# Mixer head of a hybrid decoder layer: order of the first product, and low parts of the mixer weights on VectorE

## The chip, the cores and the metric

One core of a Trainium2 chip runs the whole layer in one launch. The metric is the device time of one execution in microseconds, as the median of several. Engines are called PE (TensorE), ACT (ScalarE), DVE (VectorE), POOL (GpSimd) and SP (SyncE, which issues most DMAs).

## The reference

Input x is 512 tokens by 1024 features, float32. With `rms_norm` as usual, the layer computes:

```
hn = rms_norm(h, ln_mix);  z = hn @ w_in          # 1024 -> 2560: rec_x | gate | q | k | v, 512 each
y_rec = rms_norm(rglru_mixer(rec_x, gate, ...))   # conv of width 4, sigmoid gates, linear scan, * gelu(gate)
y_att = diff_attention(q, k, v, cos, sin, ...)    # 4 heads, partial rotary, two softmaxes, causal
h = h + concat(y_rec, y_att) @ w_out              # 1024 -> 1024
h = h + moe_ffn(rms_norm(h, ln_moe))              # 64 experts, top 8, and a shared one
h = h + sigmoid(rms_norm(h, ln_ple) @ w_pg) * (p @ w_pp);  out = rms_norm(h, ln_f)
```

Everything up to the line with `w_out` is the mixer. Only its code is touched by the change.

## The kernel before

The products of the mixer split both operands into a high part (rounded to the fast float32r form) and a low part (what the rounding left), and add three products: high by low, high by high, low by high. So `split_products` (L1712 on) issues three matmuls for each block of 128 rows, on lines L1720 to L1722.

**Weights.** The mixer's weights come in seven chunks of 2 MB, each in four quarters of 512 KB: chunks 0, 1, 2 are the columns of q, k and v, chunks 3 and 4 those of rec_x and gate, chunks 5 and 6 the upper and lower half of `w_out`. SP loads a quarter to `wraw` as soon as the low part of the same quarter of the chunk before has been computed (`load_chunk`). ACT copies it to the high part `wh` (`split_hi`, L681), once PE has read that quarter of the chunk before (`quarter_read`). The low part `wl` is wraw minus wh (`split_lo`): POOL does quarters 0 and 2 (L1619), DVE quarters 1 and 3 (L1027). There is one buffer for each of wraw, wh and wl.

**Head.** For each of four tiles of 128 tokens: ACT sums squares of the tile (L663) and takes a root (L676), DVE scales the row (`row`, L1021), PE transposes it in two halves of four blocks (`row_T_`, L1702) to PSUM banks 0 to 3. ACT takes the high part of the first half (L686), DVE the high part of the second (L1034) and the low parts of both (L1035, L1037). All four tiles go through this before PE starts the first product; ACT splits the first quarter of chunk 0 ahead of its last tile work, and the others behind it. SP issues x tile by tile, then chunk 0, then the positions, then small columns. After the head DVE computes the rotary angles (L1056 to L1071), then the lambda of the attention and a softplus of the recurrence (L1074 to L1101, a chain of tiny operations), and only then starts on the products' results.

**Products and rotary.** Twelve units (q, k, v by four tiles) of 24 matmuls follow, in PSUM banks 0 and 1. ACT copies each out (L721), DVE applies the rotary factors (`rope`, L1113 to L1118), PE transposes q and k by heads (L1740), DVE copies that to SBUF (L1124). Chunk n+1 is split while the last unit of chunk n runs.

**Slots.** Then a hand-written order of nine slots k = 0 to 8 mixes attention and recurrence: in each, PE runs one unit of rec_x or gate (`z_unit(k)`), `pv` of two earlier attention steps (L1785), two gate matmuls (L1732), the scores of two steps (L1770) and transposes of their weights (L1778). DVE does the convolution (L1142 to L1146), the maxima (`smax`, L1155 to L1159), the weights (`combine`, L1164 to L1170) and the scan (L1216), and then in slots 4 to 7 the gelu polynomial (L1221, L1222), with `gated` (L1176, L1178) a slot later; ACT the copies, sigmoids, exponentials and roots. Chunk 4 is split at the start of slot 3 and chunk 5 at the start of slot 7, all four quarters in one piece on ACT, DVE and POOL. POOL also multiplies the input gate into the recurrence and squares y.

**Tail of the mixer.** Eight half units `rec_half` multiply y_rec with chunk 5 (L1720 on); DVE adds them to h (`rec_residual`, L1233) and splits the transposed attention output (L1249, L1250). Chunk 6 is split when the last `rec_half` has read chunk 5, and eight half units `mix_half` multiply y_att with it. Router, shared expert, 64 experts and the final part follow; they are the same in both kernels.

Of the kernel before, what the change touches and what calls it, by code (L numbers as in the profile page):

```python
# [16 lines left out]
P = 128  # L17
T = 512
# [55 lines left out]
def build_layer(nc, x, p, positions, ln_mix, w_in, conv_w, conv_b, w_a, b_a, w_i, b_i, rg_lambda,  # L74
# [3 lines left out]
    with ctx:  # L78
# [88 lines left out]
        rp = pre(4, 8, RH)  # L167
        ysq = MX[:, 2564:2564 + RC * T].rearrange("p (c t) -> p c t", c=RC)
# [123 lines left out]
        w_lo_v = sem("w_lo_v")  # L292
        w_lo_g = sem("w_lo_g")
# [11 lines left out]
        row_evac_a = sem("row_evac_a")  # L305
        row_evac_v = sem("row_evac_v")
# [125 lines left out]
        HALVES = 2  # L432
        SH_BANK = (5, 6, 7, 6)
# [20 lines left out]
        def quarter_read(eng, j, q):  # L454
# [3 lines left out]
            if q < 3:  # L458
                eng.wait_ge(w_read, 3 * (j - 1) + q + 1)
            elif j <= 5:  # L460
                eng.wait_ge(z_full, WIN_UNITS[j - 1])
            else:
                eng.wait_ge(rec_full, NT * HALVES)

# [40 lines left out]
        def _(eng):  # L505
            for t in range(NT):
                eng.dma_start(h[:, t, :], x_v[t]).then_inc(x_in[t], 16)

            def load_chunk(j):
# [6 lines left out]
            load_chunk(0)  # L516
# [8 lines left out]
            with nc.allow_non_contiguous_dma(reason="a number for each token"):  # L525
                eng.dma_start(posi[:, :], positions[0].rearrange("(t p) -> p t", p=P)).then_inc(positions_in, 16)
# [125 lines left out]
        def _(eng):  # L652
# [25 lines left out]
            def split_hi(j, q):  # L678
                eng.wait_ge(raw_in[q], 16 * (j + 1))
                quarter_read(eng, j, q)  # L680
                act.activation(wh[:, q, :], wraw[:, q, :], ACT.Copy).then_inc(w_hi, 1)  # L681

            def row_evac(n, t):

                eng.wait_ge(row_T, HALVES * (NT * n + t) + 1)
                act.activation((hT if n else ah)[:, 0:4, t * P:(t + 1) * P],  # L686
                               PS[:, (2 * t) % 4, :].rearrange("p (c n) -> p c n", n=P), ACT.Copy).then_inc(row_evac_a, 1)


            eng.wait_ge(consts, 1)  # L690
            sqrt_table()
            for t in range(NT):
                eng.wait_ge(x_in[t], 16)
                squares(0, t)
                root(0, t)
                if t:
                    row_evac(0, t - 1)
# [7 lines left out]
            eng.wait_ge(lam_v, 3)  # L705
            act.activation(lam[:, 2:4], lam[:, 0:2], ACT.Exp).then_inc(lam_a, 1)
            act.activation(spt[:, 1, :], spt[:, 0, :], ACT.Exp).then_inc(lam_a, 1)


            for n in range(3 * NT):  # L710
# [10 lines left out]
                act.activation(dst, PS[:, n % 2, :], ACT.Copy).then_inc(z_free, 1)  # L721

# [52 lines left out]
            for k in range(NSLOT + 1):  # L775
# [7 lines left out]
                if k in (RC - 1, 2 * RC - 1):  # L783
                    for q in range(4):
# [220 lines left out]
        def _(eng):  # L1005
# [18 lines left out]
            def split_lo(j):  # L1024
                for q in (1, 3):
                    eng.wait_ge(w_hi, 4 * j + q + 1)
                    v.tensor_tensor(wl[:, q, :], wraw[:, q, :], wh[:, q, :], ALU.subtract).then_inc(w_lo_v, 1)  # L1027

            def x_evac(t):

                tile = slice(t * P, (t + 1) * P)
                PSa, PSb = (PS[:, (2 * t + j) % 4, :].rearrange("p (c n) -> p c n", n=P) for j in range(2))
                eng.wait_ge(row_T, HALVES * t + 2)
# [1091 lines left out]
```

## Time and profile before

| | |
|---|---|
| time, median of 3 runs | 1104.61 us (1104.36 to 1105.97) |
| profiled execution, its own time | 1103.74 us |
| span of the profiled execution | 1102.1 us |
| PE busy | 1021.2 us, 93% |
| DVE busy | 818.7 us, 74% |
| ACT busy | 580.2 us, 53% |
| POOL busy | 191.8 us, 17% |
| chain that ended last | PE 77%, DVE 15%, ACT 4%, issue 2% |

An average over the span hides that the mixer (up to some 270 us) and the expert loop have different limits: in the page's slices PE is at 9 tenths in nearly all of the expert loop, and at 7 or less in several slices of the first quarter. Rows marked with "<-" give the engine's idle time ahead of an instruction and what ended it.

### The profile page before, as it was taken

The numbers are of one execution on the slowest core, as the hardware profiler recorded it, in microseconds if no ns is written. First come the engines' busy times: TensorE is split into PE (matmuls) and PEld (weight loads), VectorE is DVE, ScalarE is ACT, GpSimd is POOL, SyncE is SP. The second block draws the span as 40 slices with busy tenths as digits, with TensorE's granted clock in tenths as the row PEclk, the third lists the DMA queues.
The fourth block names the chain that finished last, engine by engine and source line by source line (L and its number), as shares of the span: only waits on it lengthen the run. The fifth ranks groups of instructions, "written<-read, shape, count | busy, mean of one in ns | idle before, by whom it ended". The sixth has DMA issues, their size and how long they took to land.

```text
span 1102.1 us, 14854 instructions
## 1 busy us (share of the span) xinstructions
PE 1021.2 (93%) x4502; PEld 734.6 (67%) x4503; DVE 818.7 (74%) x1364; ACT 580.2 (53%) x809; POOL 191.8 (17%) x173
## 2 busy tenths in 40 slices
PE   4999787699988999999999999999999999999796
PEld 3787455577535777777777777777677777766385
DVE  6644887664577787877878878878787787767797
ACT  5223876511124655655665665565565566555556
POOL 3111120310000211221221221221122123111000
PEclk8999988799998999999999999999999999999998
DMA  7332020232307899999999998998898899998771
GB/s 210 106 111 77 1 77 0 95 154 101 128 23 271 317 358 360 361 369 358 365 363 354 359 350 348 350 356 334 338 357 333 336 363 364 386 407 316 305 309 77
DMA packets 69521, 290.60 MB, mean 264 GB/s; under 512 B 22384, under 2 KB 22896, under 8 KB 43376
## 3 DMA queue, kind: packets, MB, share of 16 engines
q1 hardware_dynamic: 50192, 255.54, 60.7%
q0 software_dynamic: 19008, 33.60, 8.1%
q10 hardware_dynamic: 288, 1.05, 0.3%
q8 instruction: 18, 0.29, 0.1%
q14 instruction: 15, 0.12, 0.0%
HBM read 286.97 MB, written 38.80 MB: 296 GB/s over the span
## 4 chain that ended last, share of the span: by engine, by line
PE 77%; DVE 15%; ACT 4%; issue 2%; DMA 1%; POOL 0%; SPq 0%; POOLq 0%; ACTq 0%; DVEq 0%
PE PS L1986 21%; PE PS L1964 11%; PE PS L1966 11%; PE PS L1965 11%; PE PS L1951 5%; PE PS L1720 3%; PE PS L1721 3%; PE PS L1722 3%; PE PS L1974 2%; DVE wl L1027 2%; DVE h L1521 1%; DVE h L1520 1%; PE PS L1861 1%; PE PS L1926 1%; DVE mx L1156 1%
## 5 line engine op out<-in xcount | busy, mean ns | idle before, releaser
L1332 DVE TENSOR_TENSOR ul<-RU,uh 128x2048 fp32r<-128x2048 f32 x132 | 296.6, 2289 | 46.7 <-ACT uh L853 46.7
L853 ACT ACTIVATE uh<-RU 128x2048 fp32r<-128x2048 f32 x132 | 246.2, 1926 | 3.8 <-issue 3.8
L1986 PE MATMUL PS<-WD,WK 128*128 128x512 f32 x528 | 239.1, 596 | 2.7 <-issue 2.2
L1964 PE MATMUL PS<-ul,xgh 128*128 128x512 f32 x528 | 213.6, 404 | 0.0
L1966 PE MATMUL PS<-uh,xgl 128*128 128x512 f32 x528 | 207.6, 393 | 0.0
L1965 PE MATMUL PS<-uh,xgh 128*128 128x512 f32 x528 | 206.5, 391 | 0.0
L1986 PEld LDWEIGHTS PS<-WD,WK 128*128 128x128 f32 x528 | 100.5, 191 | 104.1 <-issue 98.4
L1651 POOL DMA_INDIRECT routed<-WK,ixd x66 | 68.0, 1030 | 522.5 <-DVE WK L1348 493.3
L841 ACT ACTIVATE xgh<-PS 128x512 fp32r<-128x512 f32 x132 | 71.7, 595 | 95.3 <-PE PS L1951 95.3
L1348 DVE TENSOR_SCALAR WK<-PS,wgt 128x512 f32<-128x512 f32 x66 | 49.6, 751 | 91.1 <-PE PS L1986 91.1
L1966 PEld LDWEIGHTS PS<-uh,xgl 128*128 128x128 f32 x528 | 99.7, 189 | 22.2
L1965 PEld LDWEIGHTS PS<-uh,xgh 128*128 128x128 f32 x528 | 100.1, 190 | 19.3
L1964 PEld LDWEIGHTS PS<-ul,xgh 128*128 128x128 f32 x528 | 100.5, 190 | 18.4
L889 ACT ACTIVATE WK<-PS,wgt 128x512 f32<-128x512 f32 x66 | 45.4, 687 | 92.5 <-PE PS L1986 92.5
L1951 PEld LDWEIGHTS PS<-ident,WK 128*128 128x128 f32 x528 | 68.6, 190 | 33.4 <-issue 30.6
L1325 DVE TENSOR_TENSOR xgl<-PS,xgh 128x512 fp32r<-128x512 f32 x132 | 84.4, 681 | 1.2 <-ACT xgh L841 1.0
L1643 POOL DMA_INDIRECT WK<-hf_rows,ixg x66 | 68.2, 1033 | 93.5 <-issue 60.0
L875 ACT ACTIVATE WK<-PS 128x256 f32<-128x256 f32 x66 | 25.3, 383 | 92.3 <-PE PS L1966 92.3
L1951 PE MATMUL PS<-ident,WK 128*128 128x128 f32 x528 | 69.4, 275 | 1.6 <-DVE xtab L1480 0.8
L1720 PE MATMUL PS<-wl,ah 128*128 128x512 f32 x160 | 65.7, 411 | 5.5 <-POOL wl L1619 3.0
L1721 PE MATMUL PS<-wh,ah 128*128 128x512 f32 x160 | 63.8, 398 | 0.0
L1722 PE MATMUL PS<-wh,al 128*128 128x512 f32 x160 | 63.6, 397 | 0.0
(271 smaller groups left out, 1356.9 us busy)
## 6 DMA issues: line engine op xcount, KB each, us to landing
RU<-in_w_dram SPq DMA_DIRECT2D x132, 1024.0 KB, 7.7
WD<-in_w_dram SPq DMA_DIRECT2D x66, 1024.0 KB, 11.6
TL<-routed SPq DMA_DIRECT2D x16, 1024.0 KB, 12.6
wraw<-in_w_in_dram SPq DMA_DIRECT2D x20, 512.0 KB, 4.7
wraw<-in_w_out_dram SPq DMA_DIRECT2D x8, 512.0 KB, 4.9
TL<-in_w_ple_gate_dram SPq DMA_DIRECT2D x2, 2048.0 KB, 10.5
h<-in_x_dram SPq DMA_DIRECT2D x4, 512.0 KB, 6.7
swu<-in_ws_dram SPq DMA_DIRECT2D x2, 1024.0 KB, 5.9
```

The costliest lines, as they stand in the source:

```text
L841: act.activation(xgh[:, s % 2, 4 * j:4 * j + 4, :], PS[:, 2 + j, :].rearrange("p (c n) -> p c n", n=P), ACT.Copy).then_inc(tx_evac, 1)
L853: act.activation(up_half(uh[w][:, :], g), up_half(RU[:, w, :], g), ACT.Copy).then_inc(up_hi, 1)
L1325: v.tensor_tensor(xgl[:, s % 2, 4 * j:4 * j + 4, :], PS[:, 2 + j, :].rearrange("p (c n) -> p c n", n=P), xgh[:, s % 2, 4 * j:4 * j + 4, :] ...
L1332: v.tensor_tensor(up_half(ul[w][:, :], g), up_half(RU[:, w, :], g), up_half(uh[w][:, :], g), ALU.subtract).then_inc(up_lo, 1)
L1720: pe.matmul(PS[:, bank, :], ahi, blo, start=(q == 0 and n == 0), stop=False)
L1721: pe.matmul(PS[:, bank, :], ahi, bhi, start=False, stop=False)
L1722: mm = pe.matmul(PS[:, bank, :], alo, bhi, start=False, stop=end)
L1951: mm = pe.transpose(PS[:, 2 + j, c * P:(c + 1) * P], xg[:, s % 2, :].rearrange("p (q c) -> p c q", c=KC)[:, 4 * j + c, :], ident[:, :])
L1964: pe.matmul(up_bank(s % 2), xh, up_cols(ul[w][:, :], c), start=(c == 0), stop=False)
L1965: pe.matmul(up_bank(s % 2), xh, up_cols(uh[w][:, :], c), start=False, stop=False)
L1966: mm = pe.matmul(up_bank(s % 2), xl, up_cols(uh[w][:, :], c), start=False, stop=(c == KC - 1))
L1986: mm = pe.matmul(PS[:, 6 + n, :], hTe[:, s % 2, c, :], wdn[w][:, c, n * BANK:(n + 1) * BANK], start=(c == 0), stop=(c == FC - 1))
```

## The change

- Head: SP issues the positions first, then x tiles 0 and 1, quarters 0 and 1 of chunk 0, x tile 2, quarters 2 and 3, x tile 3. PE transposes tiles 0 and 1 only, then starts the first unit (tile 0); tile 2 is transposed behind it and tile 3 behind the second unit. A unit of q waits only for its own tile. The transposes go to PSUM banks 4 to 7, a bank being free when DVE has taken its low part. ACT takes all high parts of x, DVE all low parts.
- ACT and DVE take the tiles and the quarters of chunk 0 in a written order: norms of tiles 0 and 1, high and low parts of tile 0, quarters 0 and 1, norm of tile 2, quarters 2 and 3, tile 1, norm of tile 3, rotary angles. The high and low parts of tiles 2 and 3 move into the loop over the units, and lambda and softplus behind the rotary of unit 1.
- Low parts of the weights: all 28 quarters on DVE, none on POOL. One semaphore `w_lo` counts them, in order.
- Chunk 4's quarters are spread over slot 3 instead of standing at its start; chunk 5's stand at the end of slot 7.
- Chunk 6: quarters 0 to 2 get high and low parts in buffers of their own (the memory of qT, kT and v, free when the last `pv` is done), so their split waits for `att_pv` and not for the reads of chunk 5. DVE computes their low parts ahead of `rec_residual(2)`, that of quarter 3 behind `rec_residual(6)`.

The core of the diff (buffers, SP's order, the order of the head, of unit loop, slots and tail on each engine):

```
+            WS = after_attention.enter_context(nc.sbuf_tensor("WS", [P, 10240], F32R))
+        last_hi = [WS[:, a:a + 2 * BANK] for a in (0, H * T, 8192)] + [wh[:, 3, :]]
+        last_lo = [WS[:, a + 2 * BANK:a + 4 * BANK] for a in (0, H * T, 8192)] + [wl[:, 3, :]]
...
-            if q < 3:
+            if j == 6 and q < 3:
+                eng.wait_ge(att_pv, NS)
+            elif q < 3:
                 eng.wait_ge(w_read, 3 * (j - 1) + q + 1)
...
-                        eng.wait_ge((w_lo_g, w_lo_v)[q % 2], 2 * (j - 1) + q // 2 + 1)
+                        eng.wait_ge(w_lo, 4 * (j - 1) + q + 1)
...
-            load_chunk(0)
+            load_x(0)
+            load_x(1)
+            load_chunk(0, (0, 1))
+            load_x(2)
+            load_chunk(0, (2, 3))
+            load_x(3)
...
+            x_norm(0)
+            x_norm(1)
+            x_hi(0)
             split_hi(0, 0)
-            row_evac(0, NT - 1)
-            for q in range(1, 4):
-                split_hi(0, q)
-
+            split_hi(0, 1)
+            x_norm(2)
+            split_hi(0, 2)
+            split_hi(0, 3)
+            x_hi(1)
+            x_norm(3)
...
                 act.activation(dst, PS[:, n % 2, :], ACT.Copy).then_inc(z_free, 1)
+                if n < 2:
+                    x_hi(n + 2)
+                if n == 1:
+                    eng.wait_ge(lam_v, 3)
...
-                if k in (RC - 1, 2 * RC - 1):
-                    for q in range(4):
-                        split_hi(4 + k // RC, q)
                 if k < 2 * RC:
                     evac_z(k)
+                if k == RC - 1:
+                    split_hi(4, 0)
...
+                if k == RC - 1:
+                    split_hi(4, 1)
                 if 1 <= k <= RC:
                     gates(k - 1)
+                if k == RC - 1:
+                    split_hi(4, 2)
+                    split_hi(4, 3)
...
+                if k == 2 * RC - 1:
+                    for q in range(4):
+                        split_hi(5, q)
...
+            x_row(0)
+            x_row(1)
+            x_lo_(0)
+            split_lo(0, (0, 1))
+            x_row(2)
+            split_lo(0, (2, 3))
+            x_lo_(1)
+            x_row(3)
...
                 if n % NT == NT - 1:
                     split_lo(n // NT + 1)
+                if n < 2:
+                    x_lo_(n + 2)
                 if n < 2 * NT:
                     rope(n)
                 if n:
                     evac_qk(n - 1)
+                if n == 1:
+                    small_terms()
...
-                if k in (RC - 1, 2 * RC - 1):
-                    split_lo(4 + k // RC)
                 if k < RC:
                     conv(k)
+                if k == RC - 1:
+                    split_lo(4, (0,))
...
+            split_lo(6, range(3))
             for u in range(2, 6):
                 rec_residual(u)
...
             rec_residual(6)
-            split_lo(6)
+            split_lo(6, (3,))
             rec_residual(7)
...
-                    b = (2 * t + j) % 4
-                    if t >= 2:
-                        eng.wait_ge((row_evac_a, row_evac_v)[j], NT * n + t - 1)
+                    b = (2 * t + j) % 4 + (0 if n else X_BANK)
+                    if t >= 2 and n == 0:
+                        eng.wait_ge(row_lo, HALVES * (t - 2) + j + 1)
...
+            x_T(0)
+            x_T(1)
...
+                if j == 0:
+                    eng.wait_ge(row_lo, HALVES * (t + 1))
...
+                if n < 2:
+                    x_T(n + 2)
```

The other three quarters of chunk 4 on DVE stand behind the scaling of the gate, behind `combine` and behind the scan of slot 3; the four of chunk 5 behind the gelu polynomial of slot 7. POOL loses every `split_lo`. `x_T(t)` is the wait for the scaled row and `row_T_`; `x_hi(t)` and `x_lo_(t)` are two operations each, one for a half; `x_row(t)` is the mean square and the scaling; `small_terms()` is lambda and softplus as before.

## Rows read from the trace of the kernel before

**Rows 1.** Stretches: length, busy PE, PEld, DVE, ACT, POOL; granted clock, DMA share, GB/s.

```profile
0.00:14.50 14.50, 3.70 (x16) 3.16 (x17) 6.11 (x13) 7.02 (x14) 3.70 (x18) 1.00 0.87 307
...
22.90:26.40 3.50, 3.25 (x7) 2.17 (x8) 3.50 (x2) 1.79 (x2) 2.02 (x1) 0.50 0.68 156
...
30.55:102.30 71.75, 69.97 (x323) 56.82 (x321) 31.75 (x88) 20.63 (x27) 16.33 (x6) 1.00 0.28 91
...
251.20:1102.10 850.90, 820.47 (x3600) 579.74 (x3598) 654.36 (x1034) 459.07 (x558) 137.92 (x133) 0.99 0.81 315
```

**Rows 2.** Timeline of the head: start, duration, engine, line, tiles.

```profile
5.97 1.06 ACT L663 ACTIVATE WK<-h 128x1024 f32<-128x1024 f32 x1 [3.24 <-DMA h<-in_x_dram]
...
9.21 3.70 PE L1702 MATMUL PS<-ident,WK 128*128 128x128 f32 x16 [9.21 <-DVE WK L1021]
...
22.16 0.68 DVE L1037 TENSOR_TENSOR al<-PS,ah 128x512 fp32r<-128x512 f32 x1
...
22.94 0.77 PE L1720 MATMUL PS<-wl,ah 128*128 128x512 f32 x1 [2.15 <-DVE al L1037]
```

**Rows 3.** Durations of the splits in ns, min/median/max, one line each.

```profile
L1027 DVE TENSOR_TENSOR wl<-wraw,wh x14: 1212/2792/3380, 22.8 to 246.3; 128x1024 fp32r<-128x1024 f32 x14
...
L1619 POOL TENSOR_TENSOR wl<-wraw,wh x14: 2372/3031/3352, 18.8 to 245.2; 128x1024 fp32r<-128x1024 f32 x14
...
L681 ACT ACTIVATE wh<-wraw x28: 1039/1048/1063, 17.6 to 244.6; 128x1024 fp32r<-128x1024 f32 x28
```

**Rows 4.** Timeline, ACT's copies of units 4, 8, 9 and 10.

```profile
55.92 0.60 ACT L721 ACTIVATE MX<-PS 128x512 f32<-128x512 f32 x1 [4.38 <-PE PS L1722]
...
79.65 0.60 ACT L721 ACTIVATE WK<-PS 128x512 f32<-128x512 f32 x1 [4.39 <-PE PS L1722]
...
85.56 0.60 ACT L721 ACTIVATE WK<-PS 128x512 f32<-128x512 f32 x1 [5.31 <-PE PS L1722]
...
91.00 0.60 ACT L721 ACTIVATE WK<-PS 128x512 f32<-128x512 f32 x1 [4.84 <-PE PS L1722]
```

**Rows 5.** Groups by line and form, DVE, 0 to 60 us: busy us, mean ns.

```profile
L1021 DVE SCALAR_TENSOR_TENSOR WK<-h,rstd,gain 128x1024 f32<-128x1024 f32 x4 | 5.1, 1286 | 0.1
```

**Rows 6.** The positions: SP's issue, and the DMA view's us to landing.

```profile
5.14 0.60 SPq L526 DMA_DIRECT2D posi<-in_positions_dram  x1
...
posi<-in_positions_dram SPq DMA_DIRECT2D x1, 2.0 KB, 11.1
```

**Rows 7.** Timeline: DVE's first angle, lambda and rotary operations.

```profile
27.06 0.16 DVE L1056 CAST posf<-posi 128x4 f32<-128x4 int32 x1
...
29.75 0.22 DVE L1076 CUSTOM_DVE_ANT_0 ljunk<-lqk 128x64 f32<-128x64 f32 x1
...
36.76 0.22 DVE L1113 TENSOR_TENSOR MX<-MX,cs 128x64 f32<-128x64 f32 x1
```

**Rows 8.** Timeline of slots 3 and 4.

```profile
136.02 6.59 DVE L1027 TENSOR_TENSOR wl<-wraw,wh 128x1024 fp32r<-128x1024 f32 x2
...
152.75 1.68 PE L1785 MATMUL PS<-WK 128*128 128x128 f32 x8 [3.47 <-ACT WK L763]
...
155.74 1.23 DVE L1216 TENSOR_TENSOR_SCAN WK<-MX 128x512 f32<-128x512 f32 x1
...
161.20 0.58 ACT L754 ACTIVATE WK<-PS,nmx 128x384 f32<-128x384 f32 x1
```

**Rows 9.** Timeline of slot 7 on DVE.

```profile
196.02 0.69 DVE L1178 SCALAR_TENSOR_TENSOR WK<-MX,WK 128x512 f32<-128x512 f32 x1
...
202.12 0.42 DVE L1155 TENSOR_TENSOR PS<-PS,cmask 128x256 f32<-128x256 f32 x1
...
203.04 1.39 DVE L1159 TENSOR_SCALAR nmx<-mx 128x2 f32<-128x2 f32 x1
```

**Rows 10.** Timeline of PE at the first half unit of chunk 6.

```profile
245.44 0.47 PE L1720 MATMUL PS<-wl,ah 128*128 128x512 f32 x1 [1.72 <-POOL wl L1619]
...
249.74 0.50 PE L1720 MATMUL PS<-wl,ah 128*128 128x512 f32 x1
```

More of the change, by code:

```diff
@@ L120, in build_layer @@
         uh, ul = (uh0, uh1), (ul0, ul1)
+        with ExitStack() as after_attention:
+            WS = after_attention.enter_context(nc.sbuf_tensor("WS", [P, 10240], F32R))
         with ExitStack() as not_in_loop:
@@ L505, in _, with load_x, load_chunk @@
         def _(eng):
-            for t in range(NT):
+            with nc.allow_non_contiguous_dma(reason="a number for each token"):
+                eng.dma_start(posi[:, :], positions[0].rearrange("(t p) -> p t", p=P)).then_inc(positions_in, 16)
+            def load_x(t):
                 eng.dma_start(h[:, t, :], x_v[t]).then_inc(x_in[t], 16)
-            def load_chunk(j):
-                for q in range(4):
+            def load_chunk(j, quarters=range(4)):
+                for q in quarters:
                     if j:
-                        eng.wait_ge((w_lo_g, w_lo_v)[q % 2], 2 * (j - 1) + q // 2 + 1)
+                        eng.wait_ge(w_lo, 4 * (j - 1) + q + 1)
                     dst = wraw[:, q, :].rearrange("p (c n) -> p c n", n=BANK) if j < 5 else wraw[:, q, :]
                     eng.dma_start(dst, quarter(j, q)).then_inc(raw_in[q], 16)
-            load_chunk(0)
+            load_x(0)
[4 more added lines that the diff above has]
+            load_x(3)
             def small(dst, src):
@@ L680, in split_hi, with x_hi, x_norm @@
                 quarter_read(eng, j, q)
-                act.activation(wh[:, q, :], wraw[:, q, :], ACT.Copy).then_inc(w_hi, 1)
+                act.activation(split_parts(j, q)[0], wraw[:, q, :], ACT.Copy).then_inc(w_hi, 1)
             def row_evac(n, t):
                 eng.wait_ge(row_T, HALVES * (NT * n + t) + 1)
[L686 to L692, printed above, removed]
+                act.activation(hT[:, 0:4, t * P:(t + 1) * P],
+                               PS[:, (2 * t) % 4, :].rearrange("p (c n) -> p c n", n=P), ACT.Copy).then_inc(row_half0, 1)
+            def x_hi(t):
+                for j, half_done in enumerate((row_half0, row_half1)):
+                    eng.wait_ge(row_T, HALVES * t + j + 1)
+                    act.activation(ah[:, 4 * j:4 * j + 4, t * P:(t + 1) * P],
+                                   PS[:, X_BANK + (2 * t + j) % 4, :].rearrange("p (c n) -> p c n", n=P), ACT.Copy).then_inc(half_done, 1)
+            def x_norm(t):
                 eng.wait_ge(x_in[t], 16)
@@ L1022, in row, with split_lo, x_lo_, x_row @@
                                               in1=gain_f if n == 3 else gain[:, :], op0=ALU.mult, op1=ALU.mult)
[L1024 to L1025 removed]
+            def split_lo(j, quarters=range(4)):
+                for q in quarters:
+                    hi, lo = split_parts(j, q)
                     eng.wait_ge(w_hi, 4 * j + q + 1)
[L1027 to L1033, printed above, removed]
[L1034 to L1037 removed]
+                    v.tensor_tensor(lo, wraw[:, q, :], hi, ALU.subtract).then_inc(w_lo, 1)
+            def x_lo_(t):
+                for j, half_done in enumerate((row_half0, row_half1)):
+                    eng.wait_ge(half_done, t + 1)
+                    v.tensor_tensor(al[:, 4 * j:4 * j + 4, t * P:(t + 1) * P],
+                                    PS[:, X_BANK + (2 * t + j) % 4, :].rearrange("p (c n) -> p c n", n=P),
+                                    ah[:, 4 * j:4 * j + 4, t * P:(t + 1) * P], ALU.subtract).then_inc(row_lo, 1)
+            def x_row(t):
+                mean_square(0, t)
+                row(0, t, rowbuf[:, t, :]).then_inc(row_done, 1)
             def row_evac(n, t):
```

121 lines of the change are left out of this document (53 added, 68 removed).

## The prediction

> **What bounds the kernel now.** I read the busy times by stretch first, then the timeline of each engine in the mixer, the durations of the splits, and the chain of waits. From 251.2 on PE is busy 820.47 of 850.90 us and nothing of the change touches that part [rows 1]; I carry it over as it is, only shifted. So the question is how much earlier the first `mix_half` ends. Before it there are four places. (a) The head: PE has only the 16 and 16 transposes to do until 22.94, when the low part of the last tile ends its wait (22.16 + 0.68) [rows 2]. (b) The twelve units: PE is busy 69.97 of 71.75 us [rows 1], so here time is only shifted; one unit takes 91.00 - 85.56 = 5.44 us, with the q or k transposes 85.56 - 79.65 = 5.91 [rows 4]. (c) The slots, a ping-pong of ACT, DVE and PE, in which the splits of chunks 4 and 5 stand as blocks. (d) The change from chunk 5 to chunk 6, where PE waits [rows 10].
>
> **Price of a low part.** On DVE it takes between 1.21 and 3.38 us, on POOL 2.37 to 3.35 [rows 3]. The long ones on DVE lie beside POOL's. With POOL out of it I take 1.21 for each, and keep 2.8 (the median) as the other end. Then all four quarters cost DVE 4.85 us, where the two in slot 3 alone took 6.59 [rows 8]. A high part is 1.05 [rows 3].
>
> **Head, worked forward.** The positions go first and cost SP's queue 0.60 us [rows 6], so x tile 0, and with it the first transposes, come at 9.21 + 0.64 = 9.85, and 16 of them end at 13.55 [rows 2]. I assume the data in time: tile 0 was used at 5.97 [rows 2], and 307 GB/s over 14.5 us [rows 1] are 4.45 MB, in the some 11.6 us since the first byte, so a piece of 512 KB follows the one before in an estimated 1.4 us and the last, x tile 3, is there before 17. ACT: high parts of tile 0 to 12.4, quarters 0 and 1 to 14.4, squares of tile 2 (1.06 and some 0.2 for the sum [rows 2]) to 15.6. DVE: row 1 to 11.5, low parts of tile 0 (0.68 each [rows 2]) to 13.2, quarter 0 from 13.5 to 14.8, quarter 1 to 16.0, then the row of tile 2 (its root in between, 1.29 for the row [rows 5]) to 17.9, quarters 2 and 3 to 19.1 and 20.3, tile 1's low parts to 21.7, the row of tile 3 to 23.6, and the angles (29.75 - 27.06 = 2.7 [rows 7]) to 26.4. PE starts unit 0 at 14.8. A quarter of a unit is 5.44 / 4 = 1.36 at full clock and twice that at the 0.50 that was granted there before [rows 1]. Unit 0 is then bound by its last quarter, ready at 20.3: it ends at 22.0 (at half clock in the end, 23.1). Tile 2 is transposed to 23, unit 1 ends at 28.5, tile 3 to 29.4.
> Here a new wait shows. Unit 0's result is copied only after the Sin at 26.5, tile 2's high parts follow on ACT, its low parts on DVE to 29.4, then `rope(0)` of about 1.05 us; so the q transposes behind tile 3's have to wait until 30.5, PE idles 1.1. Units 2 and 3 run to 36.5 and 42.5. DVE does tile 3's low parts, `rope(1)`, and then the 7.0 us of lambda and softplus (36.76 - 29.75 [rows 7]) to 40.6, `rope(2)` and the copy to 42.3, quarter 0 of chunk 1 to 43.5: a stall of 0.6. Unit 4 ends at 49.1. It was copied at 55.92 [rows 4], so it ended at 55.8. The head gives **6.7 us**. In the later chunk changes PE's small gaps on POOL's slow quarters go; of the 1.78 us idle in the stretch [rows 1] I count 0.3. Sum 7.0. Ends: 5.0 (half clock through unit 0, and unit 2 held 0.9 longer) and 8.0 (no stall at units 2 and 4).
>
> **Slot 3.** Chunk 4's block goes away, and the four quarters stand between DVE's other work. Before, DVE's block ended at 142.6 and the scan of the slot at 156.97 [rows 8], 14.35 of other work. Now that work starts at 136.0, and with 4.85 of splits the last quarter is ready at 136.0 + 14.35 + 4.85 = 155.2, or 153.5 if the part of that work that was stretched by POOL or waited for ACT's root shrinks. PE's unit 4 needs it for its last quarter: 154.9 to 156.6, and 1.4 more at half clock, as PE has idled between quarters. Before, unit 4 was long done and `pv` started at 152.75, held by ACT [rows 8]; now it starts behind the unit. From it to the exponentials at 161.20 there were 8.45 us of `pv`, gates, sigmoids and table loads [rows 8]. The gates need unit 4's copy either way, so part of this overlaps. All of it in series would be 154.9 + 8.45 - 161.20 = +2.1 us, with half clock +3.6; with the overlap about 0. The spread takes a block of 6.6 us from DVE and hands nearly all of it back as a wait of PE. I take a **loss of 1.5**, ends 0 and 4.
>
> **End of slot 7.** Chunk 5's block leaves the front: DVE is free at 196.7, and the maxima start there and not at 202.12, 5.4 earlier; one tiny operation that took 1.39 beside POOL [rows 9] gives 1.2 more. Behind the polynomial 4.85 are added, with a wait of some 0.4 for ACT's first high part, and `gated(3)` stands behind them. Net gain 5.4 + 1.2 - 4.85 - 0.4 = **1.4**, ends 0 and 2.5. ACT's four high parts (4.2 us) end 2 us before DVE's low parts, so they are hidden.
>
> **Chunk 6.** The first `mix_half` waited from 243.72 to 245.44, and its fourth quarter began at 249.74 [rows 10], ending with it at about 250.6. Now three quarters are ready: ACT's high parts follow the root of the attention norm at 226.8, DVE's low parts (3.65 us) stand ahead of `rec_residual(2)`, where PE still has four half units (2.72 each) and DVE waits for them anyway; that cover costs nothing unless DVE comes more than 3 us late to the transposed output. Their loads (issued when chunk 5's low parts are done, before 210) have landed. Quarter 3 still needs the last read of chunk 5 at 243.7: high part to 244.8, low part to 246.05, its three matmuls (0.68) to 246.75. Gain 250.6 - 246.75 = **3.85**, ends 2.5 and 4.3 (no wait at all: 243.72 + 2.72).
>
> **Sum** against the profiled execution: 1103.74 - 7.0 + 1.5 - 1.4 - 3.85 = 1093.0. Its own time lay 0.87 below the median of 1104.61, so 1093.9 for the median.
>
> **A rule against the order.** The positions landed 11.1 us after their issue, behind 4 MB of x and weights [rows 6]; now x stands behind them. In the sum they cost their issue alone. The Trainium skill ("DMA: Bandwidth & Descriptors", sections "Queues, rings and completion order" and "Rules for kernel authors") says that each DMA engine consumes a queue's descriptors in ring order and that a transfer whose last dimension is not contiguous becomes one descriptor for each element. By that rule the 512 elements are ahead of tile 0, and what they need of the engines' time is added; this case's trace shows only the 11.1 us, most of which is the queue before them. It is the second rival.
>
> **Rivals.**
> 1. *The low part on VectorE does not cost 1.21.* If the long durations are DVE's own and not POOL's doing, each costs 2.8, 1.6 more. On the path are four in the head, four in slot 3, four in slot 7 and one at chunk 6: 13 x 1.6 = 20.7 us more, 1093.9 + 20.7 = 1114.6, slower than before. It decides from 0.85 us more each (2.06). For it: the median of fourteen. Against it: the shortest of the same line, 1.21, where POOL was through, and that DVE's tiny operation in rows 9 was stretched too. 0.03.
> 2. *The positions hold x.* If tile 0 comes up to 11.1 us later, the head's 7.0 becomes a loss of 4, and 1093.9 + 11.1 = 1105.0, no change. Against it: 2 KB, and they landed late because of what was ahead. A delay of 2 us would give 1096. 0.04 for no change.
> 3. *The slots give back more.* The spread quarters make PE late in slot 3 at half clock (+4), the head's new waits cost 2 more, slot 7 nothing: 1093.9 + 2.5 + 2 + 1.4 = 1099.8. For it: every one of these waits is a chain of three engines. 0.23.
> 4. *The forecast*, 1090.5 to 1097: 0.70.
>
> **Range and chances.** A measurement of this kernel tells about 0.2%, 2.2 us, from no change. Case 4 and most of case 3 are faster: faster 0.93; case 2 at its end is the same: 0.04; case 1 is slower: 0.03. The range takes case 4 and two thirds of case 3: 1090 to 1099.
>
> **What would show it.** In the changed profile: low parts of 1.2 us in all 28 rows (else rival 1); first squares within 1 us of 6.6 (else rival 2); unit 0 started near 15 and ended near 22, unit 4's copy near 49; the first copy of the slots 7 us earlier; in slot 3 PE waiting for DVE's fourth quarter; the maxima of slot 7 directly behind `gated(2)`; the first `mix_half` without a wait at its start and ended 10 to 11 us earlier; the expert loop at the same length. What would make it wrong: a loss in slot 3 beyond 4 us, or x late.

## The result, and the profile after

| | before | after |
|---|---|---|
| time, median | 1104.48 us (4 runs, 1104.32 to 1105.97) | 1088.97 us (4 runs, 1087.24 to 1092.96) |
| ratio | | 0.9866, interval 0.984 to 0.9892 |
| profiled execution, its own time | 1103.74 us | 1087.24 us |
| its span | 1102.1 us | 1085.6 us |

The kernel became 15.5 us faster. The sign was forecast; the time, 1093.9 with a range from 1090, was not: 1088.97 lies 1.0 us below the range.

Page of the kernel after: busy times (PE's 1021.2 and POOL's 191.8 us of before are down), then busy tenths of PE and its granted clock in 40 slices of 27 us.

```profile
PE 1015.3 (94%) x4502; PEld 731.6 (67%) x4503; DVE 810.6 (75%) x1374; ACT 582.3 (54%) x813; POOL 151.9 (14%) x159
...
PE   5999677799988999999999999999999999999796
...
PEclk9999988699998999999999999999999999999999
```

The stretches of [rows 1] in the kernel after, where they now lie (length, then busy PE, PEld, DVE, ACT, POOL, granted clock, DMA share, GB/s):

```profile
0.00:14.50 14.50, 3.44 (x16) 3.10 (x17) 7.92 (x28) 7.26 (x13) 3.72 (x18) 1.00 0.88 316
14.50:21.70 7.20, 5.84 (x24) 4.54 (x25) 6.59 (x12) 5.50 (x11) 0.00 (x0) 1.00 0.55 53
21.70:93.00 71.30, 71.30 (x339) 59.03 (x339) 35.48 (x105) 24.30 (x34) 0.00 (x0) 1.00 0.37 119
...
236.60:1085.60 849.00, 820.22 (x3603) 578.51 (x3601) 654.63 (x1034) 459.26 (x558) 138.33 (x133) 0.99 0.82 315
```

From 21.7 to 93.0 PE doesn't idle at all, where it had idled 1.78 us of [rows 1]. The last line is the part behind the mixer: PE is busy 820.22 us there, 820.47 before.

The head, timeline of the kernel after (answers to [rows 2, 4, 6 and 7]). Columns: start, duration, engine, line, tiles; the last line shown is the copy of unit 4:

```profile
0.79 0.45 SPq L516 DMA_DIRECT2D posi<-in_positions_dram  x1
...
5.18 0.17 DVE L1083 CAST posf<-posi 128x4 f32<-128x4 int32 x1 [5.05 <-DMA posi<-in_positions_dram]
...
6.48 1.06 ACT L678 ACTIVATE WK<-h 128x1024 f32<-128x1024 f32 x1 [3.72 <-DMA h<-in_x_dram]
...
9.94 3.44 PE L1740 MATMUL PS<-ident,WK 128*128 128x128 f32 x16 [9.94 <-DVE WK L1055]
...
14.87 0.47 PE L1759 MATMUL PS<-wl,ah 128*128 128x512 f32 x1 [1.49 <-DVE wl L1062]
...
18.86 0.50 PE L1759 MATMUL PS<-wl,ah 128*128 128x512 f32 x1 [0.99 <-DVE wl L1062]
...
22.75 0.26 ACT L728 ACTIVATE cs<-ang 128x64 f32<-128x64 f32 x1
...
47.07 0.60 ACT L742 ACTIVATE MX<-PS 128x512 f32<-128x512 f32 x1 [4.45 <-PE PS L1761]
```

The durations of the low parts, min/median/max in ns (answers to [rows 3]; the second line is the three quarters in the new buffers):

```profile
L1062 DVE TENSOR_TENSOR wl<-wraw,wh x25: 1199/1219/1226, 13.5 to 234.5; 128x1024 fp32r<-128x1024 f32 x25
L1062 DVE TENSOR_TENSOR WS<-wraw,WS x3: 1218/1219/1219, 218.8 to 221.1; 128x1024 fp32r<-128x1024 f32 x3
```

DVE's row at 5.18 shows an error of mine, in the section on the change and in the prediction: the rotary angles don't stand behind tile 3's row. They stand ahead of the first row and begin at 5.18, while DVE waits for x anyway.

Slots 3 and 7, the sums of squares and chunk 6 in the kernel after (answers to [rows 8 to 10]):

```profile
130.74 0.47 PE L1759 MATMUL PS<-al,wh 128*128 128x512 f32 x1 [2.40 <-DVE wl L1062]
...
135.23 0.50 PE L1759 MATMUL PS<-al,wh 128*128 128x512 f32 x1 [2.86 <-DVE wl L1062]
...
143.56 0.51 PE L1759 MATMUL PS<-al,wh 128*128 128x512 f32 x1 [1.50 <-DVE wl L1062]
...
145.93 1.88 PE L1771 MATMUL PS<-MX 128*128 128x512 f32 x4
...
151.37 0.58 ACT L781 ACTIVATE WK<-PS,nmx 128x384 f32<-128x384 f32 x1
...
185.86 0.69 DVE L1217 SCALAR_TENSOR_TENSOR WK<-MX,WK 128x512 f32<-128x512 f32 x1
186.47 0.42 DVE L1194 TENSOR_TENSOR PS<-PS,cmask 128x256 f32<-128x256 f32 x1
...
187.39 0.30 DVE L1198 TENSOR_SCALAR nmx<-mx 128x2 f32<-128x2 f32 x1
...
192.52 4.62 DVE L1062 TENSOR_TENSOR wl<-wraw,wh 128x1024 fp32r<-128x1024 f32 x4
...
197.78 0.69 DVE L1217 SCALAR_TENSOR_TENSOR WK<-MX,WK 128x512 f32<-128x512 f32 x1
...
200.46 6.93 PE L1868 MATMUL PS<-ones,MX 128*128 128x1 f32 x32
...
235.78 0.50 PE L1759 MATMUL PS<-wl,ah 128*128 128x512 f32 x1 [0.43 <-DVE wl L1062]
```

In slot 3 PE now waits for DVE ahead of each quarter of its unit (2.40, 2.86, 1.48 and 1.50 us). In slot 7 the maxima follow `gated(2)` at once; the tiny operation of 1.39 us is 0.30. At chunk 6 one wait of 0.43 is left of those in [rows 10].

The account of the two profiled executions, each step as the gain in the time of one milestone over the milestone ahead of it:

| stretch | before | after | gain | predicted |
|---|---|---|---|---|
| start to copy of unit 4 | 55.92 | 47.07 | 8.85 | 6.7 |
| to the first copy of the slots | 102.45 | 93.00 | 0.60 | 0.3 |
| to the second scan | 134.88 | 125.43 | 0 | 0 |
| slots 3 and 4, to the exponentials | 161.20 | 151.37 | 0.38 | -1.5 |
| slots 5 and 6, to `gated(2)` | 196.02 | 185.86 | 0.33 | 0 |
| slot 7, to `gated(3)` | 209.85 | 197.78 | 1.91 | 1.4 |
| to the first `rec_half` | 217.63 | 207.25 | -1.69 | 0 |
| to the second half unit of chunk 6 | 250.53 | 236.59 | 3.56 | 3.85 |
| mixer | | | 13.94 | 10.75 |
| the rest, to the end of the span | 1102.1 | 1085.6 | 2.56 | 0 |

### The profile page after: what moved, and what is told of

It reads as the page before. It is cut to its first block, busy times and chain, and to the rows that moved or that the text cites. A ratio compares the mean times of both kernels' runs of the same rounds, so it can differ in the third digit from the quotient of the medians.

```text
span 1085.6 us, 14856 instructions
## 1 busy us (share of the span) xinstructions
PE 1015.3 (94%) x4502; PEld 731.6 (67%) x4503; DVE 810.6 (75%) x1374; ACT 582.3 (54%) x813; POOL 151.9 (14%) x159
## 4 chain that ended last, share of the span: by engine, by line
PE 77%; DVE 14%; ACT 4%; DMA 3%; issue 2%; DVEq 0%; SPq 0%; ACTq 0%
PE PS L2029 19%; PE PS L2007 10%; PE PS L2009 10%; PE PS L2008 10%; PE PS L1994 5%; PE PS L1759 4%; PE PS L1760 4%; PE PS L1761 4%; PE PS L2017 2%; DVE ul L1380 2%; PE PS L2097 1%; DVE wl L1062 1%; DMA TL<-in_w_ple_gate_dram 1%; DMA RU<-in_w_dram 1%; PE PS L1904 1%
## 5 line engine op out<-in xcount | busy, mean ns | idle before, releaser
L2008 PEld LDWEIGHTS PS<-uh,xgh 128*128 128x128 f32 x528 | 100.0, 189 | 19.3
L2007 PEld LDWEIGHTS PS<-ul,xgh 128*128 128x128 f32 x528 | 100.4, 190 | 18.5
L1759 PE MATMUL PS<-wl,ah 128*128 128x512 f32 x136 | 55.2, 406 | 2.9 <-DVE wl L1062 2.9
L1760 PE MATMUL PS<-wh,ah 128*128 128x512 f32 x136 | 53.7, 395 | 0.0
L1761 PE MATMUL PS<-wh,al 128*128 128x512 f32 x136 | 53.7, 395 | 0.0
## 6 DMA issues: line engine op xcount, KB each, us to landing
WD<-in_w_dram SPq DMA_DIRECT2D x66, 1024.0 KB, 12.3
TL<-in_w_ple_gate_dram SPq DMA_DIRECT2D x2, 2048.0 KB, 12.3
```

The lines of the kernel that those rows point to most:

```text
L1759: pe.matmul(PS[:, bank, :], ahi, blo, start=(q == 0 and n == 0), stop=False)
L1760: pe.matmul(PS[:, bank, :], ahi, bhi, start=False, stop=False)
L1761: mm = pe.matmul(PS[:, bank, :], alo, bhi, start=False, stop=end)
L2007: pe.matmul(up_bank(s % 2), xh, up_cols(ul[w][:, :], c), start=(c == 0), stop=False)
L2008: pe.matmul(up_bank(s % 2), xh, up_cols(uh[w][:, :], c), start=False, stop=False)
```

## The experiments

Each variant is made from the kernel after, unless it says otherwise. All ratios are to the kernel before. "Rest" is the time from the first store of rows behind the mixer to the store of the output; the code of that part is the same in all.

**The kernel after once more**, a control.

> The changed kernel again, unaltered. Both theories expect the mixer as in its first trace: ACT's copy of unit 4 at 47.1, of the first slot at 93.0, the last quarter of the first mix_half at 235.8 us. For the whole I expect 1087 to 1093 us. If the 2.5 us that the profiled run gained behind the expert loop is the change's doing, it comes again beside a span near 1085.6; if it is a difference between executions (mine), it comes and goes while the mixer stands still.

Measured: 1091.78 us (1087.98 to 1097.94), 0.9888 (0.9841 to 0.9935). The store behind the mixer came at 246.77, and at 243.40 in the first trace: the same code has 3.4 us more of mixer. I had expected the mixer to stand still, and it did not. Slots 3 and 4 took 27.87 us where they took 25.94. The windows of both, first trace and then this one:

```profile
133.00:142.00 9.00, 5.29 (x12) 3.24 (x12) 7.95 (x16) 7.09 (x16) 0.00 (x0) 0.66 0.38 124
142.00:150.00 8.00, 6.50 (x34) 4.16 (x34) 2.74 (x4) 4.68 (x12) 0.00 (x0) 0.96 0.21 66
```

```profile
133.00:142.00 9.00, 4.78 (x12) 3.12 (x12) 7.96 (x16) 7.44 (x16) 0.00 (x0) 0.69 0.39 139
142.00:150.00 8.00, 6.49 (x17) 4.55 (x17) 1.86 (x2) 3.04 (x9) 0.00 (x0) 0.50 0.18 68
```

The granted clock from 142 to 150 is 0.96 in one and 0.50 in the other, and the four gate matmuls behind unit 4 take 1.88 us (first trace, 145.93) and 2.74:

```profile
148.34 2.74 PE L1771 MATMUL PS<-MX 128*128 128x512 f32 x4
...
153.66 0.58 ACT L781 ACTIVATE WK<-PS,nmx 128x384 f32<-128x384 f32 x1 [0.55 <-DVE nmx L1198]
```

So against 26.32 before, slots 3 and 4 lose 1.55 us in this execution, and gain 0.38 in the other. Five more traces below have these slots as they are here; over all seven they take 25.94 (twice), 26.61, 27.20, 27.21, 27.22 and 27.87 us. The forecast loss of 1.5 is the worst of these outcomes. The Trainium skill ("TensorE: Matmul & The Clock Gate", Part 1, "What's actually happening") says, of the slow matmuls at a kernel's start, that their number differs from run to run of the same kernel. These two traces differ so in the middle of the kernel, by 1.9 us.

The rest differs too: 831.2 us here, 827.0 in the first trace. 2.94 us of it is one wait of PE, to which the profile gives no releaser. By the code PE waits there for the down weights of an expert, and the load of these (SP's line below, 19.2 us from issue to landing) landed at 972.98, 0.09 us before PE went on:

```profile
953.75 1.20 SPq L601 DMA_DIRECT2D WD<-in_w_dram  x1
...
973.07 1.19 PE L2029 MATMUL PS<-WD,WK 128*128 128x512 f32 x1 [2.94 <-issue]
```

In all fourteen traces this matmul starts 0.09 us behind the landing. The load took 16.4 us in the first trace of the kernel after, where PE idled 0.06 us, and 18.5 before, where it idled 2.23.

**The kernel before once more.** Here is its own spread.

> The kernel before once more, for a second trace of it. In one trace of the changed kernel the first store of the transposed rows, just behind the mixer, is issued at 243.40 us and in another at 246.77, as PE was granted full clock in slot 3 in the one and half clock in the other. The question is whether the kernel before varies too. Theory (its PE finishes the first unit of chunk 4 long before DVE needs it, so its slot 3 doesn't hang on the clock there): that store within 1 us of 257.32, first scan to exponentials of step 8 within 0.5 us of 26.32. Rival (every kernel's mixer varies by 2 to 3 us from one execution to the next, whatever its order): 254 to 260, slot 3 off by over 1 us.

Measured: 1104.32 (1100.36 to 1106.85), 0.9998 (0.998 to 1.0016). The store came at 258.10 (257.32 in the first trace), slots 3 and 4 took 26.31 (26.32). The theory holds: it is the spread order that hangs on the granted clock. Elsewhere its stages do vary, by about 1 us: slots 5 and 6 took 33.83 us, 34.82 in the first, sums of squares to first `rec_half` 5.98, 4.97 in the first, and the half units of chunk 5 another 0.6 more. At the store these leave 0.8.

**Angles behind tile 3's row**, as I had wrongly said of the change: the block with `inv` moves from ahead of `x_row(0)` to behind `x_row(3)`.

> The changed kernel, with the rotary angles on DVE behind the row of tile 3, where my prediction had them, and not ahead of the first row. Theory: the 2.1 us by which the head beat my working are this misplacement. Then Sin comes near 26 instead of 22.75, rope(0) near 29.6, PE waits some 0.7 us at the first q transposes, lambda and softplus end 3 to 3.5 later, and unit 4 is copied at 48.3 to 49.3 instead of 47.07; whole +1.2 to +2.2 us. Rival: PE is the bound from unit 0 on and the place is without effect: unit 4 copied at 47.1 to 47.6.

Measured: 1093.45 (1087.46 to 1095.63), 0.9911 (0.9891 to 0.9932). Unit 4 was copied at 47.46; in the two traces of the kernel after, at 47.07 and 47.43. The angles' place is worth nothing that these traces tell apart, so my first explanation of the head's surplus fell. But this trace is the head that I had worked out, and can be held against the working. Its `rope(0)` and the wait in front of the q transposes:

```profile
25.64 0.19 DVE L1107 TENSOR_SCALAR ang<-ang 128x64 f32<-128x64 f32 x1
...
27.20 1.29 DVE L1067 TENSOR_TENSOR al<-PS,ah 128x512 fp32r<-128x512 f32 x2 [1.37 <-ACT ah L707]
...
29.48 0.66 PE L1780 MATMUL PS<-ident,MX 128*128 128x128 f32 x4 [0.18 <-DVE MX L1154]
```

I had the q transposes at 30.5 with 1.1 us of idle PE, they came at 29.48 with 0.18: a step of DVE or ACT was rounded up in each line of the chain (tile 3's row to 23.6 for 23.05, the Sin to 26.5 for 25.9, the low parts to 29.4 for 28.4). The stall of 0.6 at unit 4 never came, as lambda and softplus took 6.2 us (32.15 to 38.37 in the kernel after) and not 7.0. With some 0.2 of rounding in units 2 and 3, that is the working's end of unit 4, 49.1, less the 47.26 here: 1.84.

**All tiles first** in the head, with the rest of the change kept: SP's loads, ACT, DVE and PE take the four tiles ahead of chunk 0, as in the kernel before (`load_x(0..3)`, then `load_chunk(0)`; `x_T(0..3)` ahead of the first unit).

> The changed kernel with the old order of the head: x tiles 0 to 3 before chunk 0 on SP, all four tiles scaled, transposed and split before the first unit, ACT with all high and DVE with all low parts; angles ahead of the rows and all low parts of the weights on DVE stay. Theory: the interleaving is worth most of the 8.85 us by which unit 4's copy came earlier: unit 0 starts at 22 to 23.5 and unit 4 is copied at 53.5 to 55.5, whole +6.5 to +8.5 us. Rival: the angles ahead of the rows and the cheaper low parts do it, unit 4 at 50 or earlier.

Measured: 1097.16 (1091.43 to 1101.13), 0.9933 (0.9909 to 0.9957); first copy of the slots at 100.32, 7.3 us later than in the kernel after. The start of the first product:

```profile
23.72 0.76 PE L1755 MATMUL PS<-wl,ah 128*128 128x512 f32 x1 [2.64 <-DVE wl L1058]
```

The interleaving gives 7.0 to 7.3 us (against 93.36 and 93.00 in the two traces of the kernel after) of the 9.45 that the head and units gained.

**Vector engine only**: the kernel before, whose DVE takes all four low parts of a chunk, in the old places.

```diff
-                for q in (1, 3):
+                for q in range(4):
...
-                    g.tensor_tensor(wl[:, q, :], wraw[:, q, :], wh[:, q, :], ALU.subtract).then_inc(w_lo_g, 1)
```

> The kernel before with one part of the change: DVE computes all four low parts of each chunk, in one piece at the old places; POOL computes none. Order of the head, slots and chunk 6 as before. It asks how much of the gain comes from POOL's silence alone. Theory A (what costs time is DVE standing still beside POOL: in the kernel with quarters 0 and 2 back on POOL two rotary operations of 0.22 us took 2.19 and 2.26 us at the first change of chunk, and PE waited 2.53 us): the first product still starts near 23 us, the rotary operations are 0.22 us everywhere, unit 4 is copied 1 to 2 us earlier than 55.92, slots 3 and 7 give 1.5 to 2 us each (6.6 us of block become 4.9), chunk 6 about 1; in all 4 to 7 us, 1097.5 to 1100.5. Rival B (the gain needs the new order; a low part more on DVE is on the path, as DVE does four where it did two): within 2 us of the kernel before, 1102.5 to 1106.5.

Measured: 1099.52 (1095.88 to 1101.44), 0.9943 (0.9925 to 0.9961): 5.7 us of gain from this alone; theory A's sum holds. In the trace the mixer is 3.7 us shorter (the store at 253.61, 257.32 before), and the rest 2.7. The places don't all hold: unit 4 was copied at 56.09 and not earlier. PE's wait ahead of its q transposes fell from 1.57 to 0.48 us, but the first product started at 24.13, 1.2 later than before, as PE now waited 3.33 us for DVE's first low part. The gain lies in slots 3 and 4 (24.36 us for 26.32), in slot 7 (12.50 for 13.83) and in chunk 6. Four low parts in one piece take DVE no longer than four single ones, and less than its two had taken in [rows 8]:

```profile
135.60 4.60 DVE L1026 TENSOR_TENSOR wl<-wraw,wh 128x1024 fp32r<-128x1024 f32 x4
```

**Quarters 0 and 2 back on POOL**, everything else of the change kept (POOL's `split_lo` and its semaphore as before).

> The changed kernel with its new order and buffers, but POOL does the low parts of quarters 0 and 2 again (28 quarters, 14 and 14). Theory: DVE's rows of this line go back from 1.21 to 2.2 to 3.4 us, and the path loses 1 to 2.5 us in the head (unit 4 copied at 48 to 49.5), 1 to 2 in slot 3, 1 to 2 at the end of slot 7, nothing at chunk 6: whole +3 to +6 us. Rival: POOL's half is as good as DVE's second half, since two engines share the quarters: within 1 us of the changed kernel, at slots and head alike.

Measured: 1101.25 (1099.24 to 1103.8), 0.9973 (0.996 to 0.9986). I had expected a loss of 3 to 6 us against the kernel after, and it is 12.3 against its first median, 9.5 against that of the control: the new order is worth little with POOL at work. 6.7 us of it are there when unit 4 is copied (53.79 for 47.07), where I had expected 1 to 2.5. This trace shows one of the reasons. Three engines at the first change of chunk, DVE, POOL and PE:

```profile
41.12 2.19 DVE L1151 TENSOR_TENSOR MX<-MX,cs 128x64 f32<-128x64 f32 x1
43.23 0.21 DVE L1152 TENSOR_TENSOR MX<-MX,cs 128x64 f32<-128x64 f32 x1
...
43.75 2.26 DVE L1155 TENSOR_TENSOR MX<-MX 128x64 f32<-128x64 f32 x1
...
40.82 2.40 POOL L1671 TENSOR_TENSOR wl<-wraw,wh 128x1024 fp32r<-128x1024 f32 x1 [19.65 <-ACT wh L697]
...
43.54 2.38 POOL L1671 TENSOR_TENSOR wl<-wraw,wh 128x1024 fp32r<-128x1024 f32 x1 [0.32 <-ACT wh L697]
...
46.20 1.12 PE L1795 MATMUL PS<-ident,MX 128*128 128x128 f32 x4 [2.53 <-DVE MX L1156]
```

Two rotary operations, of 0.22 us elsewhere, begin while POOL computes a low part and end with it (41.12 + 2.19 = 43.31; POOL's 40.82 + 2.40 = 43.22). The operation between the two low parts takes 0.21. Then PE waits 2.53 us and goes on with transposes of 1.12 in place of 0.60. The Trainium skill ("SBUF — State Buffer", "SBUF: two separate sides") says that a VectorE operation with two SBUF inputs and a GpSimd one that reads SBUF exclude each other, the first having the shared ports for its whole length. Here the waiting time agrees with it, to 0.1 us.

**Chunk 4 as one block** at the front of slot 3, on ACT and DVE (`split_hi(4, q)` for all q ahead of `evac_z(3)`, `split_lo(4)` ahead of `conv(3)`).

> The changed kernel, with the split of chunk 4 in one piece at the start of slot 3 as before, but all low parts on DVE. From the scan at the end of slot 2 (start 125.43) to the first exponentials of slot 4 (151.37) the changed kernel takes 25.94 us, the kernel before took 134.88 to 161.20 = 26.32. Theory: the block on DVE alone costs 4.9 instead of 6.6, and then no quarter comes late, so the block takes 24.5 to 25.0 and is 1 to 1.5 us faster; spreading only hands the time back as PE's wait. Rival: the spread is what holds the slot down, and the block takes 27 to 29.

Measured: 1087.31 (1084.93 to 1091.16), 0.9842 (0.9823 to 0.9861). Its block of low parts, and the exponentials:

```profile
126.81 4.60 DVE L1058 TENSOR_TENSOR wl<-wraw,wh 128x1024 fp32r<-128x1024 f32 x4
...
149.84 0.58 ACT L781 ACTIVATE WK<-PS,nmx 128x384 f32<-128x384 f32 x1
```

Slots 3 and 4 took 24.17 us (from the second scan at 125.67), against 25.94 to 27.87, on average 26.9, in the seven traces that have the spread order and low parts on DVE alone. The two kernels with this block further down took 24.07 and 24.06. In these slots the spread costs: with POOL silent the block is 4.60 us, and unit 4 runs without waits and at full clock (granted 1.00 from 133 to 142, where the first trace of the spread order had 0.66). In the whole time this is not clear of the spread of executions: the intervals of both kernels overlap, and here slots 5 and 6 took 35.26 us for 34.49, so that the store behind the mixer came at 242.96, only 0.4 earlier than in the first trace of the kernel after.

**Chunk 5 at the front of slot 7** (`split_lo(5)` ahead of `smax(14)`, ACT's likewise).

> The changed kernel, with the split of chunk 5 in one piece at the start of slot 7 as before, but all low parts on DVE. From gated(2) (185.86) to gated(3) (197.78) the changed kernel takes 11.92 us, the kernel before took 196.02 to 209.85 = 13.83. Theory: most of these 1.9 us come from the cheaper low parts and not from the place, since the block is serial on DVE in either place: 12.0 to 13.0 here. Rival: the place gives it: 13.5 or more.

Measured: 1092.22 (1091.71 to 1094.09), 0.9897 (0.9879 to 0.9915). `gated(2)` to `gated(3)` took 12.50 us, 11.92 in the kernel after and 13.83 before. Of slot 7's gain of 1.9, 0.6 is the place and 1.3 POOL's silence.

**Chunk 6 without its own buffers**, split behind the last `rec_half` as before, but on DVE alone.

> The changed kernel, with chunk 6 split into the one pair of buffers again, on ACT as PE releases the quarters of chunk 5 and on DVE behind rec_residual(6), all four on DVE. From the start of the last rec_half's last quarter to the first quarter of the second mix_half the kernel before took 250.53 - 242.88 = 7.65 us, the changed one 236.59 - 232.47 = 4.12. Theory: the separate buffers give the larger part: 6.0 to 6.6 here, whole +2 to +2.5 us. Rival: the cheaper low parts give it all and the buffers nothing: 4.1 to 5.

Measured: 1095.21 (1094.08 to 1096.82), 0.9922 (0.9905 to 0.9939). From the start of the last `rec_half` to the second half unit of chunk 6: 9.69 us before (in both traces), 8.26 here, 6.16 in the kernel after. Of 3.53 us, the buffers give 2.10 and POOL's silence 1.43. The quantity that I had given, from the last quarter of the last `rec_half`, was 6.23 for an expected 6.0 to 6.6. The whole time is 3.4 us above the control's, for an expected 2 to 2.5; its trace is 0.6 us late at unit 4 already (48.06 for 47.43), ahead of anything that this edit touches. Two of this kernel's waits:

```profile
236.95 0.47 PE L1756 MATMUL PS<-wl,ah 128*128 128x512 f32 x1 [1.27 <-DVE wl L1060]
...
239.13 0.50 PE L1756 MATMUL PS<-wl,ah 128*128 128x512 f32 x1 [0.16 <-DVE wl L1060]
```

**Matmuls that keep the clock.** In slot 5 PE waits 5.88 us for ACT, and unit 6 then starts at half clock; in slot 8 it waits 5.54, and the sums of squares and the first `rec_half` run at a granted 0.50. Five float32 matmuls of 128x512 that nobody reads go ahead of the transposes of slot 5, three ahead of those of slot 8.

> The changed kernel with extra float32 matmuls of 128x512 on PE, whose results are overwritten, while it waits in front of the transposes: five in slot 5, three in slot 8. In the changed kernel's two traces the clock granted behind those waits is 0.50, unit 6 starts at it (some 2.2 us lost), the sums of squares take 6.9 us and the first rec_half starts at it (some 1.9). Theory: the slow clock after PE's waits is what these stages cost: unit 6 takes 5.5 us from start to end, the sums 3.5 to 4.5, and the whole gets 4 to 7.5 us faster. Rival: the stages wait for ACT and DVE and the clock is without effect, or the extra matmuls come in the way: 0 to 5 us slower.

Measured: 1090.52 (1087.37 to 1091.59), 0.9879 (0.9855 to 0.9904). Slot 5, PE in the kernel after and then in this one:

```profile
165.67 1.51 PE L1821 MATMUL PS<-ident,WK 128*128 128x128 f32 x6 [5.88 <-ACT ojunk L798]
```

```profile
161.28 4.56 PE L1851 MATMUL PS<-WK,ident 128*128 128x512 f32 x10
...
167.23 0.94 PE L1821 MATMUL PS<-ident,WK 128*128 128x128 f32 x6 [1.39 <-ACT ojunk L798]
```

The same transposes take 0.94 us for 1.51, and `gated(1)` to `gated(2)` 10.84 for 12.80 (13.58 in the second trace of the kernel after). Slot 8: no gain; the three ended at 195.4, PE idled 3.95 us behind them, and the granted clock of 200 to 210 was 0.50. The expected 4 to 7.5 us did not come: the whole time is 1.3 us below the control's, and 1.6 above the first median of the kernel after.

**The block of chunk 4 with five such matmuls in slot 5.**

> The changed kernel with two edits: chunk 4 split as one block at the front of slot 3 on ACT and DVE, and five float32 matmuls of 128x512 whose result nobody reads, on PE ahead of the transposes of slot 5, where it waits 5.9 us for ACT. Theory: the two gains add, as they lie in different slots: first scan to exponentials of step 8 in 24 to 24.7 us (25.9 or 27.9 in the changed kernel), gated(1) to gated(2) in 10.8 (12.8). In all 3.5 to 5 us below the changed kernel: 1084 to 1087. Rival: the gain in slot 3 was the granted clock of one execution; then slot 3 takes 26 to 28 again and the kernel is at 1086.5 to 1090.

Measured: 1087.84 (1084.54 to 1090.78), 0.9837 (0.9811 to 0.9862). The two gains stand in the trace (24.07 us and 10.85), and the store behind the mixer comes at 240.64, 2.8 before the kernel after. In the whole time most of it is not to be seen: 1087.84 lies above the expected 1084 to 1087 and in the rival's range, though the rival's 26 to 28 us for the slots did not come. The rest was 831.5 us in this trace, 827.0 in the kernel after's first.

**The same and seven in slot 8.**

> The same with seven such matmuls in slot 8 too (three were too few: PE idled 4 us behind them and the clock fell), ending at about 197 to 199, just ahead of the last transposes. Theory C (the clock is lost in the idle time ahead of them): granted clock 1.00 through the 64 small products of the sums of squares, which take 3.5 to 4.5 us in place of 6.8 to 6.9, and at the first rec_half; 4 to 5 us below the kernel without them: 1080 to 1083. Rival D (those small products load weights and stream one column each; they take 6.8 us whatever the clock is, or the clock falls in them): 6.8 us remain, 0 to 1.5 us are gained from rec_half, 1083 to 1087.

Measured: 1083.53 (1077.76 to 1090.3), 0.9805 (0.9771 to 0.9838), 4.3 us below the kernel with slot 5 alone. Theory C holds for the clock and the sums; the time lies 0.5 above its 1083. Timeline of PE in this kernel, then its windows there:

```profile
190.32 7.13 PE L1841 MATMUL PS<-WK,ident 128*128 128x512 f32 x14
...
197.51 3.63 PE L1863 MATMUL PS<-ones,MX 128*128 128x1 f32 x32
...
190.00:197.00 7.00, 7.00 (x17) 3.34 (x17) 6.96 (x8) 4.88 (x13) 1.48 (x1) 0.84 0.77 276
197.00:201.00 4.00, 4.00 (x36) 3.71 (x35) 0.96 (x2) 1.73 (x3) 0.00 (x0) 1.00 0.11 44
```

The sums take 3.63 us at a granted 1.00, where they took 6.93 at 0.50, and the store behind the mixer comes at 236.95, 3.7 us before the kernel with slot 5 alone. It is 1.95% under the kernel before, and the fastest of all; its interval ends at 0.9838, where that of the kernel after begins at 0.984.

## Why the prediction was wrong, by its own steps

- *Price of a low part*: right. 1.20 to 1.23 us in all 28 rows, so rival 1 fell.
- *Positions first*: right. They landed 4.4 us after their issue, the first squares began at 6.48 and in the second trace at 7.05, where the two traces of before have 5.97 and 6.12. That is 0.4 to 1.1 us later, for the 0.64 counted. So rival 2 fell; what the rule behind it adds is at most some 0.4 us here.
- *The head*: this step failed; it is the term that was mis-sized. Gain 8.85, forecast 6.7; with the units 9.45, forecast 7.0, beyond the upper end of 8.0. My working let DVE and ACT run ahead of PE's need too late by 1.0 us, added a stall of 0.6 that never came, and rounded units by 0.2; the trace with the angles at my place shows these 1.84. The misplaced angles explain at most 0.4 more (47.07 against 47.46), as much as two executions of one kernel differ by. The 0.3 for small gaps in the units was 0.6.
- *Slot 3*: the mechanism was right, PE waits for DVE's fourth quarter (at 143.56; with the 9.45 us that the kernel is ahead there, 153.0 in the times of before, just below the 153.5 to 155.2 worked out). The price varies from one execution to the next, between 1.55 lost, where the granted clock stayed at 0.50 from 142 to 150, and 0.38 gained, where it was 0.96. My single value held for one execution; the seven traces lose 0.5 on average. The other error is of judgement: the comparison was with a block beside POOL (6.59); a block without POOL is better in these slots by 1.8 to 3.7 us than what the change does.
- *Slot 7*: 1.91 for 1.4, within its ends.
- *Sums of squares*: missed. The sum has no term for them, and carries their stretch over at the same length without a reason. They ran at a granted 0.50 (6.79 us to the first `rec_half`, 4.97 before, and 5.98 in before's second trace), and took 1.7 us back.
- *Chunk 6*: 3.5 for 3.85, right.
- *The expert loop at the same length*: its work is the same (PE 820.22 and 820.47 us), its length not. In the fourteen traces, whatever the change, the rest took from 826.7 to 832.1 us; before 829.4 and 828.9, after 827.0 and 831.2. Part of it is the wait for one load of down weights: 2.23 us before, 2.94 in the second trace of the kernel after, 0.06 in its first. So nothing ties 2.4 of the 16.5 us between the two profiled executions to the change. What makes that load take between 16.4 and 19.3 us is open.

Of the distance to the forecast, 4.9 us in medians, head and units give 2.1 to 2.4 (the two traces of the kernel after), shown by the traces; the slots' term is between 0 and 1.9, with the clock that is granted. In the second trace the mixer's gain is 10.55 us, close to the 10.75 forecast, and that is luck: the 2.1 us that head and units gave more were taken back by the sums of squares (1.6), the tail with chunk 6 (0.7) and slots 5 and 6 (0.4). The rest lies within the spread of executions: four other executions of the same kernel had a median of 1091.78, inside the range, and all eight lie between 1087.24 and 1097.94, with a median of 1089.4, still below 1090. I had set the range by the bounds of the terms, which at their best add up to 1103.74 - 8.0 - 2.5 - 4.3 + 0.87 = 1089.8, and given nothing to this spread.

By parts, from the experiments: low parts on VectorE in the old order 5.7 us of the whole time and 3.7 of the mixer; in the stages themselves, the head's order 7.0 to 7.3, chunk 6's buffers 2.1, chunk 5's place 0.6, the spread of chunk 4 a loss of 1.8 to 3.7.

## What to carry to other kernels

Before moving an operation between VectorE and GpSimd, look for short operations of VectorE that end together with one of GpSimd: two of 0.22 us became 2.2, and PE paid for them, while four low parts on VectorE took less (4.60 us) than two beside GpSimd (6.59). A block that VectorE gets through ahead of PE's unit may be better than the same work spread, if spreading makes PE wait in small pieces: here four such waits came with a granted 0.66, the block with 1.00. And a range needs the spread of executions beside the bounds of its terms; two traces of the same kernel show it in the milestones.

## What the runs showed of the hardware that I had not expected

- Matmuls into an unused bank in a long wait kept TensorE's clock or brought it back, where they reached nearly to its end. Five of them, with 1.39 us of idle PE left behind them, gave 2.0 us in slot 5. Seven, which ended as the next transposes began, gave 3.7 us in slot 8 (granted 0.84 from 190 to 197, then 1.00). Three, with 3.95 us of idle PE behind them, gave nothing there.
- The products with one column each are not too small to be hit by the clock: 32 records of them took 3.63 us at a granted 1.00 and 6.93 at 0.50.
- The granted clock of one stretch differed between executions of the same code on the same data (0.96 and 0.50 from 142 to 150 us), and the time of slots 3 and 4 by 1.9 us with it. The whole mixer differed by 3.4 us between these two.
- A wait to which the profile gives no releaser can be one for a DMA: in all fourteen traces one matmul behind the expert loop starts 0.09 us after its weights have landed, and PE idles up to 3.0 us ahead of it.
